# More places of an arena lent to weight loads, and a shorter chain of work at the block ends that feed a norm

### Which function is being tuned?

```python
# first block (its end)
x = x + merged @ w_out[l]
h = rms_norm(x, ln2[l])
u = causal_dwconv(h @ w_up[l], ffn_conv[l], ffn_conv_bias[l])
u_gate, u_val = jnp.split(u, 2, axis=-1)
x = x + (jax.nn.silu(u_gate) * u_val) @ w_down[l]
return rms_norm(x, final_norm)

# second block, for each of two layers l
mod = c_act @ w_mod[l] + b_mod[l]
shift, scale, gate = jnp.split(mod, 3, axis=-1)
h = rmsnorm(x, norm_gain[l]) * (1.0 + scale[:, None, :]) + shift[:, None, :]
proj = h @ w_in[l]
q_a, k_a, v_a, g_a, q_i, k_i, w_i, q_b, k_b, v_b, g_b = jnp.split(proj, split_points, axis=-1)
...
att = sparse_attention(q_a, k_a, v_a, q_i, k_i, w_i, positions, rel_bias)
y_a = att.reshape(B, S, D_A) * jax.nn.silu(g_a)
...
ret = retention(q_b, k_b, v_b.reshape(B, S, N_HEADS_B, HEAD_DIM))
y_b = head_groupnorm(ret, ret_norm_gain[l]).astype(x.dtype) * jax.nn.silu(g_b)
y = jnp.concatenate([y_a, y_b], axis=-1) @ w_out[l]
x = x + gate[:, None, :] * y
```

### Which lines change?

The diff does five things.

- It lends more places of the arena. In each layer of the second block: both halves of the rotary queries and keys, the indexer's queries, after the sparse attention its work space (and in the last layer the bias tables), after the retention its values. Loans that ran from the first block into the second block's first layer now end with the first block's last projection and are given anew.
- In the last block ahead of a norm (`quiet`) the last chunk's product is not preceded by `look_ahead`.
- The down projection's block end does both halves' first part, then both halves' second part.
- The reciprocal roots ahead of the second block's first layer, one behind the other before, come from one root of a combined sum; the gains are computed ahead of the sum.
- The transposes of x after a block end wait six steps of the order, not two (PAUSES["xpose"]).

```diff
 R1 = 7
 R2 = 5
 NSTG = 7
-NLENT = 24
+NLENT = 36
 CH = 1024
 SPL = 128.0
 FH = 16
@@ -157,7 +157,7 @@
 
 
 PAUSES = {
-    "xpose": (2, 1, 1), "setup": (2, 1, 1, 1, 1), "rope": (0, 2, 1), "moba": (1, 1, 1, 4, 2, 1, 1),
+    "xpose": (6, 1, 1), "setup": (2, 1, 1, 1, 1), "rope": (0, 2, 1), "moba": (1, 1, 1, 4, 2, 1, 1),
     "bd": (0, 3, 1), "convq": (0, 1, 1, 3, 2, 1), "convk": (0, 1, 1, 3, 2, 1), "convv": (0, 1, 1),
     "z": (0, 1), "gdn": (2, 1, 1, 1, 2) + 14 * (1,) + (1, 1, 1, 1, 1, 4, 1, 1), "merge": (0, 0, 1, 1),
     "upg": (0, 1, 1), "upv": (0, 1, 1), "bias": (6,) + 12 * (2, 3, 1), "rope2": (12, 1), "modend": (3,),
...
                 inline("sumsq", 1, hf, at[0])
             if kind == "down":
                 inline("sumsq", 2, hf, at[0])
-                phase(job, 1)
-                inline("sumsq", 4, hf, at[0])
             if kind == "oevac" and at[0] == 0:
                 inline("sumsq", 3, hf, at[1])
             if kind == "ya":
                 enqueue(short, [job], 2)
             elif kind != "ga" and len(PAUSES.get(job.kind, ())) > 0:
                 enqueue(short, [job], 1)
+        if kind == "down":
+            for hf, job in enumerate(jobs):
+                phase(job, 1)
+                inline("sumsq", 4, hf, at[0])
         if kind in ("resid", "down") or (kind == "oevac" and at[0] == 0):
             xpose_later(at[-1])
...
                 j += 1
                 continue
             assert cb is b
-            look_ahead()
+            if not (b["quiet"] and k0 + m == b["kt"]):
+                look_ahead()
             assert at_split[0] > j
             steps.append(("gemm", j))
             b["end"] = (j,)
@@ -673,12 +677,12 @@
         over_yb = (gemm, b_yb[3]["end"])
         lend_ar("6144", 6144, "raw", b_up[5], over_yb)
         lend_ar("7168", 7168, "w1", b_up[7], over_yb)
-        lend_ar("8192", 8192, "raw", b_vb[0], over_yb)
-        lend_ar("9216", 9216, "raw", b_vb[0], over_yb)
+        lend_ar("8192", 8192, "raw", b_down, over_yb)
+        lend_ar("9216", 9216, "raw", b_down, over_yb)
 
     def lend_z():
-        lend_ar("10240", 10240, "w1", b_qi[0], *[(gdn_dve, ("og", bt)) for bt in range(4)])
-        lend_ar("11264", 11264, "raw", b_qi[0], *[(gdn_dve, ("og", bt)) for bt in range(4)])
+        lend_ar("10240", 10240, "w1", b_down, *[(gdn_dve, ("og", bt)) for bt in range(4)])
+        lend_ar("11264", 11264, "raw", b_down, *[(gdn_dve, ("og", bt)) for bt in range(4)])
 
     qkv(0)
...
-            [lambda: inline("ahead")] if blk == 3 else None, fresh=blk == 0)
+            [lambda: inline("ahead")] if blk == 3 else None, fresh=blk == 0, quiet=blk == 3)
         b_res = b if blk == 0 else b_res
 
...
-            lend_ar(f"L{L}4864", 4864, "raw", b_rot[L][0], before)
-            lend_ar(f"L{L}5888", 5888, "w1", b_rot[L][0], before)
-            lend_ar(f"L{L}6912", 6912, "raw", b_rot[L][0], before)
+            if L == 0:
+                lend_ar("W0", 11008, "raw", b_qi[0], before)
+                lend_ar("V0", 8960, "raw", b_vb[0], before)
+                lend_ar("V1", 9984, "w1", b_vb[0], before)
+            lend_ar(f"QB0{L}", 4864, "raw", b_rot[L][0], before)
+            lend_ar(f"QB1{L}", 5888, "w1", b_rot[L][1], before)
+            lend_ar(f"KB0{L}", 6912, "raw", b_rot[L][2], before)
+            lend_ar(f"KB1{L}", 7936, "raw", b_rot[L][3], before)
+
+        def lend_qi():
+            over = (idx_pe, ("p7", L))
+            lend_ar(f"QI0{L}", 2816, "raw", b_rot[L][1], over)
+            lend_ar(f"QI1{L}", 3840, "raw", b_rot[L][3], over)
+
+        def lend_sparse():
+            over = (sp_pe, ("pv", L, 3))
+            lend_ar(f"W{L + 1}", 11008, "raw", b_last if L else b_qi[1], over)
             if L == 1:
-                lend_ar("L18192", 8192, "raw", b_rot[L][0], before)
-                lend_ar("L19216", 9216, "raw", b_rot[L][0], before)
-                lend_ar("L110240", 10240, "w1", b_qi[L], before)
-                lend_ar("L111264", 11264, "raw", b_qi[L], before)
+                lend_ar("B0", 13312, "raw", b_last, over)
+                lend_ar("B1", 14336, "raw", b_last, over)
+                lend_ar("B2", 15360, "w1", b_last, over)
+
+        def lend_retain():
+            over = (ret_pe, ("sv", L, 3))
+            lend_ar(f"V{2 * L + 2}", 8960, "raw", b_last if L else b_vb[1], over)
+            lend_ar(f"V{2 * L + 3}", 9984, "w1", b_last if L else b_vb[1], over)
 
         add(WIN, 2304, 512, KT, "CM", h, "qi", (L, 0), [lend_start, start], fresh=True)
         add(WIN, 3328, 128, KT, "CM", h, "ki", (L,), dup=True)
...
-                else [lambda: enqueue(queue, [Job("sparse", L, hp) for hp in range(4)])])
-            b_rot[L].append(b)
-            add(WIN, 4432 + 512 * blk, 512, KT, "CM", h, "rot", (L, "k", blk))
+                else [lend_qi, lambda: enqueue(queue, [Job("sparse", L, hp) for hp in range(4)])])
+            b_rot[L][blk] = b
+            b_rot[L][2 + blk] = add(WIN, 4432 + 512 * blk, 512, KT, "CM", h, "rot", (L, "k", blk))
             b = add(WIN, 5456 + 512 * blk, 512, KT, "TM", h, "vb", (L, blk))
             if blk == 0:
                 b_vb.append(b)
         for blk in range(2):
             b = add(WIN, 1280 + 512 * blk, 512, KT, "CM", h, "glu", (L, "a", blk),
-                    None if blk else [launch(Job("retain", L, 2), Job("retain", L, 3))])
+                    [lend_sparse] if blk else [launch(Job("retain", L, 2), Job("retain", L, 3))])
             b_g.setdefault(L, b)
         for blk in range(2):
-            add(WIN, 6480 + 512 * blk, 512, KT, "CM", h, "glu", (L, "b", blk))
+            add(WIN, 6480 + 512 * blk, 512, KT, "CM", h, "glu", (L, "b", blk), None if blk else [lend_retain])
         for blk in range(4):
             b = add(t["w_out_2"][L], 512 * blk, 512, KT, "TM", f"o{L}", "oevac", (L, blk),
-                    [lambda: inline("ahead")] if blk == 3 and L == 0 else None, fresh=blk == 0)
+                    [lambda: inline("ahead")] if blk == 3 and L == 0 else None, fresh=blk == 0,
+                    quiet=blk == 3 and L == 0)
         return b
 
-    marks, b_g, b_qi, b_rot, b_vb = {}, {}, [], [[], []], []
-    b_out = None
+    marks, b_g, b_qi, b_rot, b_vb = {}, {}, [], [{}, {}], []
+    b_out = b_last = None
     for L in range(2):
         marks[L] = len(chunks)
-        last = layer2(L)
-        b_out = b_out or last
+        b_last = layer2(L)
+        b_out = b_out or b_last
 
     def first_chunk(b):
...
 
         def rstd(J, seg):
             n, = J.at
-            e.wait_ge(*rstd_dve.after("sum", n))
+            e.wait_ge(*rstd_dve.after("both" if n == 2 else "sum", n))
             if n == 0:
                 e.wait_ge(*eps_set.after("all"))
-            fn(rst[:, 0:2], rst[:, 0:2], ACT.Sqrt, bias=eps_c, scale=1.0 / D).then_inc(*rstd_act.step("root", n))
             if n == 2:
-                e.wait_ge(*rstd_dve.after("f2", n))
-                fn(rs2[:, 0:2], rs2[:, 0:2], ACT.Sqrt, bias=eps_c, scale=1.0 / D).then_inc(*rstd_act.step("rootf", n))
+                fn(rs2[:, 0:2], rs2[:, 0:2], ACT.Sqrt, bias=epsq_c, scale=1.0 / D).then_inc(*rstd_act.step("root", n))
+                fn(rst[:, 0:2], rst[:, 0:2], ACT.Sqrt, bias=eps_c, scale=1.0 / D).then_inc(*rstd_act.step("rootf", n))
+            else:
+                fn(rst[:, 0:2], rst[:, 0:2], ACT.Sqrt, bias=eps_c, scale=1.0 / D).then_inc(*rstd_act.step("root", n))
 
         def x_transposed(J, seg):
...
 
         def rstd(J, seg):
             n, = J.at
-            e.wait_ge(*sumsq.after("sq", 4 if n == 2 else n, 1, 3))
-            red(rst[:, 0:2], two(ssq), ADD).then_inc(*rstd_dve.step("sum", n))
-            e.wait_ge(*rstd_act.after("root", n))
-            e.reciprocal(rst[:, 2:4], rst[:, 0:2]).then_inc(*rstd_dve.step("inv", n))
-            if n == 2:
-                red(rs2[:, 0:2], two(ssf), ADD).then_inc(*rstd_dve.step("f0", n))
-                e.wait_ge(*rstd_dve.after("f0", n))
-                tt(rs2[:, 0:2], rs2[:, 0:2], rst[:, 2:4], MUL).then_inc(*rstd_dve.step("f1", n))
-                e.wait_ge(*rstd_dve.after("f1", n))
-                tt(rs2[:, 0:2], rs2[:, 0:2], rst[:, 2:4], MUL).then_inc(*rstd_dve.step("f2", n))
-                e.wait_ge(*rstd_act.after("rootf", n))
-                e.reciprocal(rs2[:, 2:4], rs2[:, 0:2]).then_inc(*rstd_dve.step("finv", n))
-                e.wait_ge(*rstd_dve.after("finv", n))
-                e.tensor_copy(rs2[:, 0:2], rst[:, 2:4]).then_inc(*rstd_dve.step("old", n))
-                e.wait_ge(*rstd_dve.after("old", n))
-                tt(rst[:, 2:4], rst[:, 2:4], rs2[:, 2:4], MUL).then_inc(*rstd_dve.step("both", n))
             if n >= 2:
                 L = n - 2
                 e.wait_ge(*modend_dve.after("out", L, 3))
@@ -1904,7 +1914,20 @@
                 e.wait_ge(*rstd_dve.after("gain0", n))
                 ts(gsp, gsc, 1.0 / (SPL + 1.0), MUL)
                 ts(shp, modcm[:, L, 0:16], 1.0 / (SPL + 1.0), MUL).then_inc(*rstd_dve.step("gain", n))
```

(45 more changed lines are left out.)

### What does the profiler show before the change?

One profiled execution on the slowest core, in us unless ns is written; L12 is line 12 of the kernel. 1 busy time (PEld: TensorE's weight loads), 2 busy tenths in 40 slices (PEclk: granted clock), 3 DMA queues, 4 the chain that ended last, 5 costly groups with the idle time before them and its releaser, 6 DMA issues. The chain is left out here.

```text
span 2143.3 us, 34016 instructions
## 1 busy us (share of the span) xinstructions
PE 1942.1 (91%) x13292; PEld 1801.3 (84%) x13292; DVE 1716.3 (80%) x2200; ACT 1244.2 (58%) x1921; POOL 268.8 (13%) x182
## 2 busy tenths in 40 slices
PE   5998899899999979999999987998887879988898
PEld 5788899899998879899989866997777669978786
DVE  6877777976888899988989866678878776787787
ACT  5556645645656655556666666455655474466664
POOL 0000040040010012211100100311101002121010
PEclk8989999899999999999999996999999888999999
DMA  7775556846999776888899864766778777486786
GB/s 235 242 258 190 203 186 207 297 156 228 369 336 349 244 250 209 272 292 293 286 335 328 302 215 167 227 187 230 257 250 295 257 217 233 145 273 220 258 286 234
DMA packets 270764, 536.88 MB, mean 250 GB/s; under 512 B 31880, under 2 KB 40973, under 8 KB 269581
## 3 DMA queue, kind: packets, MB, share of 16 engines
q1 hardware_dynamic: 270317, 532.62, 74.0%
q10 hardware_dynamic: 288, 2.10, 0.2%
HBM read 532.55 MB, written 2.10 MB: 249 GB/s over the span
## 5 line engine op out<-in xcount | busy, mean ns | idle before, releaser
L150 PE MATMUL ps<-hh_r,w 128*128 128x256 f32 x3560 | 914.8, 296 | 41.3 <-DVE ring_r L1795 24.6
L1795 DVE SCALAR_TENSOR_TENSOR ring_r<-ring,w 128x1024 fp32r<-128x1024 f32 x521 | 650.1, 1265 | 225.6 <-ACT w L1347 223.0
L150 PEld LDWEIGHTS ps<-hh_r,w 128*128 128x128 f32 x3560 | 711.0, 200 | 57.1 <-DVE ring_r L1795 32.4
L150 PE MATMUL ps<-hlo,ring_r 128*128 128x256 f32 x2984 | 751.2, 290 | 0.0
L1347 ACT ACTIVATE w<-ring 128x1024 fp32r<-128x1024 f32 x521 | 539.7, 1054 | 288.2 <-DMA ring<-in_w_in 122.2
L150 PEld LDWEIGHTS ps<-hlo,ring_r 128*128 128x128 f32 x2984 | 595.5, 200 | 1.3 <-issue 1.0
L150 PE MATMUL ps<-w,AR_r 128*128 128x512 f32 x644 | 259.8, 403 | 13.4 <-DVE ring_r L1795 8.0
L150 PE MATMUL ps<-hlo,AR_r 128*128 128x256 f32 x936 | 230.7, 286 | 0.0
L150 PE MATMUL ps<-ring_r,AR_r 128*128 128x512 f32 x576 | 227.9, 396 | 0.0
L1795 DVE SCALAR_TENSOR_TENSOR AR_r<-AR,w 128x1024 fp32r<-128x1024 f32 x141 | 176.5, 1271 | 39.1 <-ACT w L1347 38.7
L150 PE MATMUL ps<-AR 128*128 128x64 f32 (+5 forms) x1340 | 181.0, 296 | 17.3 <-DVE AR L1791 11.8
(11 more groups left out here) (203 smaller groups left out, 2693.0 us busy)
## 6 DMA issues: line engine op xcount, KB each, us to landing
ring<-in_w_in SPq DMA_DIRECT2D x309, 512.0 KB, 4.7
ring<-in_w_mod SPq DMA_DIRECT2D x150, 512.0 KB, 5.3
ring<-in_w_up SPq DMA_DIRECT2D x115, 512.0 KB, 5.3
ring<-in_w_out SPq DMA_DIRECT2D x81, 512.0 KB, 5.7
ring<-in_w_down SPq DMA_DIRECT2D x63, 512.0 KB, 6.0
AR<-in_w_up SPq DMA_DIRECT2D x61, 512.0 KB, 5.4
AR<-in_w_in SPq DMA_DIRECT2D x59, 512.0 KB, 5.8
X<-in_w_in SPq DMA_DIRECT2D x40, 512.0 KB, 4.9
```

Of the source, the lines that this page charges most:

```text
L150: return e.matmul(o, l, x, start=start, stop=stop, skip_group_check=True)
L1795: return e.scalar_tensor_tensor(o, a, s, b, op0, op1)
```

### How fast was the old version?

| | before |
|---|---|
| time, median of three runs | 2149.0 us (2132.38 to 2149.08) |
| profiled execution: time, span | 2145.15 us, 2143.3 us |
| TensorE matmul busy | 1942.1 us (91%) |
| VectorE busy | 1716.3 us (80%) |
| ScalarE busy | 1244.2 us (58%) |
| GpSimd busy | 268.8 us (13%) |
| DMA: moved, mean rate, share of 16 engines (main queue) | 536.88 MB, 250 GB/s, 74.0% |
| mean granted TensorE clock | 0.937 |

### Faster or slower?

Run time went down by 2.4%.

| | before | after |
|---|---|---|
| time, median | 2146.0 us (2132.4 to 2149.1) | 2093.4 us (2089.4 to 2100.2) |
| ratio, 95% interval | | 0.9764 [0.9741, 0.9787] |
| profiled execution: time, span | 2145.15, 2143.3 us | 2096.29, 2094.5 us |
| mean granted TensorE clock | 0.937 | 0.942 |

What follows compares the result with a forecast made beforehand. The prediction took TensorE, busy 91% of the span, to set the time, so its idle time counts. Savings of 12 + 3.5 + 4 + 6 = 25 us from 2149.0 us gave 2124 us, range 2101 to 2145 us at 8 in 10.

Steps and rivals of the forecast that it cites:

- the stretches of lower clock behind each gap stay: At the gaps in TensorE's work: the lower clock behind each was to remain, as the gap stays over 10 us long.
- sum of 25 us: Whole kernel: 12 us late weights, 3.5 + 4 us transposes, 6 us block ends, nearly all on TensorE's path.
- Late weights: Second block's two layers: more lent buffers save a third of TensorE's 36.2 us wait for split weights, 12 us.
- Transposes that stand too early: First layer's output projection and two earlier block ends: moving transposes of x back saves 3.5 us and 2 us each.
- Block ends: Three block ends: 3.4 us saved ahead of the second block, about 1.2 us at each other end, sum 6 us.
- The way to the other side: Boundaries and layers: loans ending earlier and more frequent returns cost some 2 us each, eating the gain, 2173 us.

Runs made afterwards that it cites:

- without the late loans: The changed kernel without the loans at the end of each layer, those places lent only when the next layer starts: 2106.7 us, ratio 0.9852 to the kernel before.

### Why was the prediction wrong?

**The main cause.** Most of the 52.6 us come because weights of the second block have more free places to land in. With the additional landing (raw) places taken away again, and all else of the change kept, the ratio to the kernel before goes from 0.9764 back to 0.9955, some 41 us of 2140. With the additional split buffers taken away it goes to 0.9833, some 15 us. The two shares overlap: without the landing places the split buffers bring nothing over the block ends alone (0.9943), and without the split buffers the landing places bring some 24 us over them (0.9943 to 0.9833). By themselves the loans give 0.9854, 31 us; the block ends 0.9943, 12 us; the later transposes 1.0005, nothing. The three sum to 2.0% of the 2.4% measured; the 0.4% that is left is no more than the uncertainty of such a sum (an estimate from the four intervals, about 0.4%).

**The step that failed: "the stretches of lower clock behind each gap stay".** The prediction's sum of 25 us counted idle time of TensorE only and so left its busy time as it was. Over the whole span the idle time fell by 28.5 us, near the sum, but the busy time fell too, by 20.3 us (1942.1 to 1921.8), for the same 13,292 matmuls. The prediction looked at the long gaps at the block ends, which do stay (11.3 us ahead of the second block), and left out the many short waits between products.

Part of the 20.3 us is the clock: the granted clock rose in stretches where TensorE had waited, from 0.94 to 0.97 in the down projection, from 0.95 to 0.97 in the first layer's rotary blocks, and from 0.64 to 0.74 in the small products of the indexer. By the clock records of the two traces TensorE was busy at the lower level, 0.50, for 218.5 us before and for 188.4 us after. The second block's first matmuls in the kernel after start 0.21 us apart at that level and 0.12 us at the full one, so 30.1 us less of it are worth at most 15 us. More executions give less: the mean granted clock was 0.941 over 32 executions of the kernel before and 0.944 over four of the kernel after, by the same reckoning some 10 us (an estimate). What the remaining 5 to 10 us of busy time are is open. With the loans alone the busy time was 13.6 us lower than before. With the block ends alone it was 4.1 us lower, which shows little, as the later transposes alone gave 3.7 us less without a gain in time. The Trainium skill, in "TensorE: Matmul & The Clock Gate", section "What's actually happening", says that the default state of this clock is the throttled one and that activity releases it; the trace agrees in the stretches just named, but the product of 16 columns told of at the end stayed at 0.50 while TensorE was busy without a gap.

**That the idle time came out near the sum is in part luck**, since its terms missed both ways, as the next three paragraphs say.

**Late weights, forecast 12 us: right in mechanism, too small.** The forecast was a third of TensorE's named waits for the second part of the split, and these did fall from 36.2 to 24.2 us. But the loans alone gave 31 us, in their profile 17.1 us of idle and 13.6 us of busy time. Part of the idle time stood under other names: in the first layer's rotary blocks all idle time was 12.8 us before and 8.5 us after, and the two layers' rotary blocks together took 14.2 us less (135.2 and 134.6 us, then 127.4 and 128.2). In the first layer's output projection ScalarE's wait for loads fell from 27.7 to some 13 us. That the landing places held these stretches up is shown by the run without the additional ones: the ratio is 0.9955, and in its profiled execution (10.7 us above that run's median) the two took 138.1 and 84.0 us, against 127.4 and 75.3 with the change.

**Transposes that stand too early, forecast 3.5 + 4 us: no gain by themselves.** The transposes of x that TensorE comes to before VectorE has written x were to wait longer, behind matmuls that can run. Later transposes alone took the wait there from 20.8 to 8.2 us and put 9.0 us on the wait for weights; the time did not move. Half was expected to come back; 9.0 of 12.6 us did, and the rest did not show in the time. The four output products of the first block's attention took 61.7 us with the change as before, where 2 us had been counted. Beside the loans the later transposes may be worth something, since the first layer's output projection took 75.3 us with everything, 81.3 with the loans alone and 85.0 without the late loans; the loans and the later transposes together, without the rest, were not run.

**Block ends, forecast 6 us: about 12 us alone.** One split fewer, sums in a row and one root were to save 6 us over three block ends. The gap ahead of the second block, called empty though TensorE runs some transposes and other short products in it, shrank from 15.7 to 11.3 us, more than the 3.4 us of the sum. The gap and the block of products behind it together took 38.4 us all the same, and 38.2 before, since TensorE ran out of split chunks and stood 7.8 us until ScalarE and VectorE came to the next split; VectorE did so 0.3 us after its last part of the norm. That this wait comes from the split left out ahead of the gap is not shown: it was 3.3 us before, 5.1 with the block ends alone, and 5.4 with the loans alone, where that split was kept. The saving shows one product later. From the end of the down projection to the end of the indexer's small products it took 52.8 us with the change and 52.5 with the block ends alone, against 59.8 before and 57.7 with the loans alone. The other half of the gain lies in the four blocks of the down projection (60.5 to 54.1 us with the block ends alone). Their ends went DVE, ACT, DVE, twice; with both halves in two passes they hold VectorE 2.9 us, not 4.5. The prediction counted that once, at the last block.

**The way to the other side.** It was feared that loans which end with the first block's last projection, and more frequent returns of lent memory, cost some 2 us at each boundary, a price for which no row was named. With the loans alone the block of products at the first boundary did take 40.4 us for 38.2, but with the small products behind it 57.7 us for 59.8, so no cost is left. The returns inside the layers cost nothing that shows: the rotary blocks, where most of them stand, got faster.

### What carries over to other kernels?

Where weights are streamed, count the free places for loads stage by stage, and lend what is idle: here the change lost some 41 of its 52.6 us without its additional landing places, and some 15 without its deeper split. Price a removed wait of TensorE with what its busy time gives back, too: here 20.3 us of busy time, at most 15 us of it by the clock, came on top of 28.5 us of idle time. Moving an instruction that waits behind others brings nothing while those wait for something else (12.6 us gone, 9.0 us back, time unchanged). And look for the saving past the stage that was changed: the shorter gap showed only one product later.

### What had not been expected of the hardware

TensorE can be busy without a gap and stay at half its clock. After a wait of 4.0 us the small product of 16 columns ran in the kernel before; the view of stretches, same columns:

```profile
1331.00:1334.00 3.00, 3.00 (x16) 3.00 (x16) 2.80 (x3) 1.06 (x1) 0.00 (x0) 0.50 0.20 72
1334.00:1337.00 3.00, 3.00 (x16) 3.00 (x15) 0.32 (x1) 0.00 (x0) 0.00 (x0) 0.50 0.00 0
1337.00:1340.00 3.00, 3.00 (x16) 3.00 (x15) 0.00 (x0) 0.00 (x0) 0.00 (x0) 0.50 0.00 0
```

TensorE's busy share is 100% and the granted clock 0.50, which is the 1.2 GHz level, from 1328 to 1343 us. In the kernel after, that wait is gone; most of the product ran at the same low clock (0.50 from 1324 to 1330 us), but it began at full clock (1.00 from 1316 to 1321 us), and the group took 14.4 us, not 21.6.
